# A product of zeros on TensorE behind each group of expert products

## The chip, the cores and the metric

The kernel runs on one NeuronCore of a Trainium2 chip. The metric is the device time of one execution in microseconds (us). The engines are TensorE (PE; PEld is its weight load), VectorE (DVE), ScalarE (ACT), GpSimd (POOL) and SyncE (SP).
## What is computed

One inference step of a hybrid decoder layer, in float32, for 512 prompt tokens and 32 decode tokens (8 sequences of 4). Each token goes through a projection, a causal convolution and an indexer-selected sparse attention, which are merged and normalised. Behind that comes the expert mixer on which this case turns: each token picks 128 of 16,384 experts (8 heads, 16 each), and an expert is one row of 1,024 numbers in `peer_u` and one in `peer_v`.

```python
def peer_ffn(x2, peer_w_query, peer_keys1, peer_keys2, peer_u, peer_v):
    ...
    ts, j = lax.top_k(cand, PEER_TOPK)
    eidx = jnp.take_along_axis(cidx, j, axis=-1)
    g = jax.nn.softmax(ts, axis=-1)
    u = peer_u[eidx]
    v = peer_v[eidx]
    a = jax.nn.gelu(jnp.einsum('nd,nhed->nhe', x2, u).astype(jnp.float32), approximate=False)
    return jnp.einsum('nhe,nhed->nd', (g * a).astype(v.dtype), v)
```

The result is layer-normalised again, `layer_norm(ALPHA * h + f)`. Keys, values and the convolution's state are outputs too.

## The kernel before

The 512 prompt tokens are four tiles of 128 (0 to 3); the 32 decode tokens are a fifth, `S_T`. Each tile passes through a *front* (rotation, transposes, indexer scores, top-k, attention), a *tail* (convolution's output, merge with `w_out`, first norm, queries and keys of the experts, routing) and the *mixer*.

The mixer of a tile works like this. For each of the 128 slots, POOL issues one indirect DMA (line 914) that fetches a `peer_u` row for every token of the tile, 128 rows of 4 KB, into one of 11 places of a ring (8 for the last tile and the decode tile); VectorE multiplies and sums it against the tile's `h` (line 2250) and so frees the place. When the 128 scores are there, ScalarE takes the Gelu and VectorE the product with the gates, and TensorE transposes the weights. Then for each token POOL fetches that token's 128 `peer_v` rows into a place, and TensorE adds them up, weighted (`expert_rows`, line 1828): the weights' column is put into a 128 x 32 matrix that is zero elsewhere, so that the product writes 32 rows of the tile's sum and changes one of them. The sum is `acc` (two banks of 512 columns in PSUM, 128 rows), started from `ALPHA * h` (line 1810); the decode tile's is `wide`.

Tokens are taken in groups: four at a time (a quad) for a tile's first tokens (80, 32 and 32 of tiles 0, 1 and 2), otherwise two (a pair). Token `k` of a quad uses columns 32 `k` to 32 `k` + 31 of TensorE. A group is written as

```python
            for half in range(2):
                for k in range(i, i + count):
                    ...
                    if half:
                        last.then_inc(summed, 1)
```

so the first 512 columns of all its tokens come first, then the second 512, and each token's last product raises `summed`. POOL waits for `summed` (or for `dotted`, for a place that held a `peer_u` block) before it issues the next fetch into that place (`fetch`, line 902). POOL issues the fetches in one fixed order, `FETCHES`: in the middle of the kernel blocks of `peer_u` of one tile alternate with blocks of `peer_v` of the tile before it.

All engines run their instructions in the order in which they were written. That order is a merge: every strand (first and second pass of the input projection, the fronts and tails of the tiles by a hand-written clock, the mixer by the fetch times plus a lag) yields a time, and the earliest strand is written next (`merge`, `run`). So on TensorE groups of expert products stand between pieces of the next tile's front and tail, and a group that waits for its rows holds up whatever is behind it. `zero` is a 128 x 128 piece of the tile `small` that POOL clears at the start; TensorE waits for that before its first product. Before the change nothing else reads it on TensorE.

Of the kernel before, what the change touches and what calls it, by code (L numbers as in the profile page):

```python
# [16 lines left out]
P = 128  # L17
# [44 lines left out]
BLK = 512  # L62
N_BLK = Z_COLS // BLK
BLK_REST = Z_COLS - N_BLK * BLK
PLACES, W_PLACES, END_PLACES = 11, 6, 8
QUAD, N_QUADS, LONE = 32, 4, 2
CONV_PARAMS = CONV_W + 3
QB = 2 * DEC_SEQ
HALF = P // 2
# [9 lines left out]
def _build(nc, io, ctx):  # L79
# [18 lines left out]
    def sb(name, cols, parts=P, dt=F32):  # L98
        return ctx.enter_context(nc.sbuf_tensor(name, [parts, cols], dt))
# [5 lines left out]
    ident = sb("ident_s", P)  # L105
    conv_p = sb("conv_p", CC * CONV_PARAMS)
    rope = sb("rope_s", 2 * ROPE_DIM)
# [103 lines left out]
    zero = small[:, 816:944]  # L211
# [190 lines left out]
    S_T = N_TILES  # L402
# [155 lines left out]
    def tokens(v):  # L558

        return N_SAMPLE if v == S_T else P  # L560
# [5 lines left out]
    def sums_before(v):  # L566

        return v * P
# [5 lines left out]
    def homes():  # L574

        last, landed, age, order = [None] * PLACES, [0] * PLACES, [0] * PLACES, None
        n_free, n_end = 3 * P // 4, [f for _, f in FETCHES].index(("v", LAST, 0))
        for n, (_, f) in enumerate(FETCHES):
            if n < n_free:
                place = W_PLACES + n % (PLACES - W_PLACES)  # L580
            elif n < n_end:
                place = (n - n_free) % PLACES
            else:
                order = order or sorted(range(END_PLACES), key=lambda p: age[p])
                place = order[(n - n_end) % END_PLACES]
            landed[place] += 16
            yield f, (place, landed[place], last[place])
            last[place], age[place] = f, n
# [303 lines left out]
    def _(pool):  # L892
# [9 lines left out]
        def fetch(f, table, numbers):  # L902

            place, _, previous = HOMES[f]
            if previous:
                kind, tile, number = previous
                if kind == "u":
                    pool.wait_ge(dotted, dots_before(tile) + number + 1)
                else:
                    pool.wait_ge(summed, sums_before(tile) + number + 1)  # L910
            elif place < W_PLACES:
                pool.wait_ge(projected_b, N_TARGETS * N_HALVES)
            offs = bass.IndirectOffsetOnAxis(ap=numbers, axis=0)
            nc.gpsimd.indirect_dma_start(ring[:, place, :], None, table, offs).then_inc(row_in[place], 16)  # L914
# [423 lines left out]
    def _(pe):  # L1338
# [451 lines left out]
        def weights_T(v):  # L1790
# [21 lines left out]
                                        skip_group_check=True)  # L1812
            last.then_inc(h_added, 1)

        def expert_rows(v, i, count):

            acc_v = wide if v == S_T else acc
            m = i // N_QUADS
            quad = sums_before(v) // N_QUADS + m
            for k in range(i, i + count):  # L1820
                place, landed, _ = HOMES["v", v, k]
                pe.wait_ge(row_in[place], landed)
            if i % N_QUADS == 0:
                pe.wait_ge(diag_ready, quad + 1)
            for half in range(2):
                for k in range(i, i + count):
                    j, place = k % N_QUADS, HOMES["v", v, k][0]
                    last = nc.tensor.matmul(acc_v[QUAD * j:QUAD * (j + 1), half * BLK:(half + 1) * BLK],  # L1828
                                            lone[:, quad % LONE, j, QUAD - 1 - m:2 * QUAD - 1 - m],
                                            ring[:, place, half * BLK:(half + 1) * BLK], start=False,  # L1830
                                            stop=(m == tokens(v) // N_QUADS - 1), skip_group_check=True)
                    if half:
                        last.then_inc(summed, 1)

        def mixer():

            for at, table, tile, number in uses():
                yield at
                if table == "u" and (tile, number) == (S_T, 0):
                    indices_T(S_T, N_SAMPLE)  # L1840
                if table == "v":
                    if number == 0:
                        weights_T(tile)
                    count = rows_at_once(tile, number)
                    if number % count == count - 1:
                        expert_rows(tile, number - count + 1, count)
# [563 lines left out]
```

## Time and profile before

| | |
|---|---|
| median of 3 runs | 2016.91 us (2011.84 to 2020.65) |
| profiled execution, span | 2084.5 us |
| TensorE (PE) busy | 1425.9 us, 68% |
| VectorE busy | 1266.9 us, 61% |
| POOL busy | 1220.6 us, 59% |
| ScalarE busy | 380.1 us, 18% |
| mean granted clock | 0.826 |
| read from HBM | 668.88 MB, 327 GB/s over the span with the writes |

The span is the time from the first to the last instruction of one execution under the profiler; it is longer than the runs without it. A *stretch* below is a part of the span, in us from its start. DMA share is the mean busy share of the 16 DMA engines; packets overlap, so it can read slightly above 1. Idle time of an engine is put down to what released it: "issue" means that the profile shows nothing it waited for.

### The profile page before, as it was taken

Reading aid. Unit: us, or ns where it says so; the run is one execution under the profiler, and the core shown is the slowest. Engines: PE = TensorE matmul, PEld = TensorE weight load, DVE = VectorE, ACT = ScalarE, POOL = GpSimd, SP = SyncE. Lnnn points to the kernel's source line nnn. Section 1 sums busy time; section 2 is a strip of 40 time slices with the busy share of each in tenths; the row PEclk is TensorE's granted clock in tenths of the full one; section 3 lists DMA queues with packets and bytes.
Section 4 is the critical chain, followed back from the end, with each engine's and each line's share of the span. In section 5 each row is a group of like instructions: output and inputs, shape, how many; then the busy total and the mean of one; then the engine's idle time right before and its main releaser. Section 6 shows DMA issues by size and latency. Waiting matters only on the chain.

```text
span 2084.5 us, 19393 instructions
## 1 busy us (share of the span) xinstructions
PE 1425.9 (68%) x6117; PEld 576.6 (28%) x6117; DVE 1266.9 (61%) x2968; ACT 380.1 (18%) x1029; POOL 1220.6 (59%) x1107
## 2 busy tenths in 40 slices
PE   7899999877864866675577876655443355876335
PEld 3554444433411234351122432311100011221001
DVE  4429955871187597948649666477399974121341
ACT  1510111472100641110045220100100011100000
POOL 1004454675567568757656777567666665456774
PEclk9999999988977965787788879878766577899769
DMA  8728999988999878979988999899999979999997
GB/s 301 317 91 303 325 350 370 321 280 307 343 348 371 332 256 300 376 277 372 370 323 309 328 354 347 290 367 365 381 345 325 365 275 383 370 324 364 335 349 291
DMA packets 207458, 682.73 MB, mean 328 GB/s; under 512 B 26902, under 2 KB 54934, under 8 KB 200788
## 3 DMA queue, kind: packets, MB, share of 16 engines
q0 software_dynamic: 157376, 581.67, 76.1%
q1 hardware_dynamic: 42971, 90.66, 12.2%
q10 hardware_dynamic: 7008, 9.17, 1.2%
q8 instruction: 49, 0.80, 0.2%
q14 instruction: 54, 0.43, 0.1%
HBM read 668.88 MB, written 12.94 MB: 327 GB/s over the span
## 4 chain that ended last, share of the span: by engine, by line
PE 31%; POOL 16%; DVE 16%; issue 14%; DMA 9%; SPq 7%; another core or an unknown queue 3%; ACT 3%; ACTq 0%; POOLq 0%; DVEq 0%
POOL rings L914 16%; PE acc L1388 6%; PE acc L1828 6%; DVE rings L2250 6%; DMA rings<-peer_v,late 5%; PE wide L1388 3%; PE wide L1412 3%; DVE small L1893 3%; SPq L715 2%; SPq L723 2%; DMA rings<-peer_u,late 2%; PE wide L1561 2%; DVE uah L1896 2%; PE acc L1355 2%
## 5 line engine op out<-in xcount | busy, mean ns | idle before, releaser
L914 POOL DMA_INDIRECT rings<-peer_u,late x544 | 648.4, 1192 | 445.1 <-DVE late L2250 150.7
L1828 PE MATMUL acc<-rings,z_stages 128*32 128x512 f32 x2048 | 527.9, 744 | 440.2 <-DMA rings<-peer_v,late 218.7
L914 POOL DMA_INDIRECT rings<-peer_v,late x544 | 563.7, 1036 | 321.4 <-issue 144.5
L2250 DVE CUSTOM_DVE_ANT_0 rings<-rings,uah 128x1024 f32<-128x1024 f32 x288 | 346.9, 1223 | 180.4 <-DMA rings<-peer_u,late 158.9
L2250 DVE CUSTOM_DVE_ANT_0 rings<-rings,late 128x1024 f32<-128x1024 f32 x256 | 308.4, 1223 | 121.2 <-DMA rings<-peer_u,late 108.4
L1828 PEld LDWEIGHTS acc<-rings,z_stages 128*32 128x32 f32 x2048 | 111.3, 125 | 801.9 <-issue 796.3
L1388 PE MATMUL acc<-rings 128*128 128x512 f32 (+1 forms) x352 | 147.3, 569 | 0.4 <-DMA rings<-w_in 0.4
L1301 ACT COPY z_stages<-late 128x4 f32<-128x4 f32 x136 | 26.0, 197 | 519.5 <-PE acc L1828 243.1
L1675 PE MATMUL wide<-keep,soft_score 128*128 128x64 f32 x320 | 61.3, 350 | 40.0 <-ACT soft_score L1120 34.1
L1561 PE MATMUL wide<-zt,ident_s 128*128 128x512 f32 x122 | 73.0, 694 | 19.4 <-ACT zt L1051 18.2
L1388 PEld LDWEIGHTS acc<-rings 128*128 128x128 f32 x352 | 62.5, 190 | 70.1 <-issue 68.9
L1051 ACT ACTIVATE zt<-uah,conv_p 128x128 f32<-128x128 f32 x244 | 76.7, 389 | 27.4 <-PE wide L1561 23.6
L1355 PE MATMUL acc<-rings 128*128 128x512 f32 (+2 forms) x176 | 68.5, 537 | 15.6 <-DMA small<-quarter 12.8
L1675 PEld LDWEIGHTS wide<-keep,soft_score 128*128 128x128 f32 x320 | 54.5, 255 | 77.0 <-ACT soft_score L1120 59.7
L1388 PE MATMUL wide<-rings,uah 128*128 128x512 f32 (+1 forms) x176 | 74.4, 564 | 0.0
L2018 DVE MAX8 uah<-zt 128x8 f32<-128x128 f32 x68 | 19.6, 288 | 89.9 <-PE bank L1532 44.7
L1532 PE MATMUL bank<-uah,w_query_s 128*128 128x128 f32 x512 | 65.3, 289 | 2.3 <-ACT uah L1078 2.1
L1532 PEld LDWEIGHTS bank<-uah,w_query_s 128*128 128x128 f32 x512 | 62.6, 203 | 11.5 <-issue 8.1
L1412 PE MATMUL wide<-w_out_s,uah 128*128 128x512 f32 x128 | 62.3, 640 | 1.3 <-issue 0.7
L1105 ACT ACTIVATE soft_score<-soft_score,small 128x128 f32<-128x128 f32 (+3 forms) x64 | 35.6, 557 | 122.1 <-DVE small L2115 106.3
L1644 PE MATMUL bank<-keep,queries 64*128 64x128 f32 (+3 forms) x128 | 57.1, 587 | 0.0
L1561 PE MATMUL wide<-z_stages,ident_s 128*128 128x512 f32 x64 | 37.9, 677 | 22.7 <-ACT z_stages L1051 18.5
(298 smaller groups left out, 1571.6 us busy)
## 6 DMA issues: line engine op xcount, KB each, us to landing
rings<-w_in SPq DMA_DIRECT2D x36, 1024.0 KB, 7.3
rings<-peer_u,late POOLq DMA_INDIRECT x544
rings<-peer_v,late POOLq DMA_INDIRECT x544
z_rows<-z_stages ACTq DMA_DIRECT2D x30, 256.0 KB
soft_score<-ln SPq DMA_DIRECT2D x6, 1024.0 KB
zt<-z_rows SPq DMA_DIRECT2D x2, 2596.0 KB
w_out_s<-w_out POOLq DMA_DIRECT2D x1, 4096.0 KB, 16.9
w_query_s<-w_query POOLq DMA_DIRECT2D x1, 4096.0 KB, 14.1
```

What stands on the lines that cost most here:

```text
L914: nc.gpsimd.indirect_dma_start(ring[:, place, :], None, table, offs).then_inc(row_in[place], 16)
L1051: last = nc.scalar.activation(scaled_of(t, k)[:, c, :], uT3[:, c, k:k + P], ACT.Copy, scale=cp[:, c, k:k + 1])
L1355: last = nc.tensor.matmul(acc[:, i % 2 * BLK + lo:i % 2 * BLK + hi], xT_0[:, k, :], w[:, c, :], start=(k == 0), stop=(k == KC - 1))
L1388: last = nc.tensor.matmul(z_bank[j][:, 0:width], x[j][:, m, :], w[:, c, :], **flags)
L1412: last = nc.tensor.matmul(dst[0:n, half * BLK:(half + 1) * BLK], lhs[:, c, 0:n], rhs[:, c, half * BLK:(half + 1) * BLK], start=(c == 0), s ...
L1532: last = nc.tensor.matmul(s_bank[hd // 4][:, hd % 4 * P:(hd % 4 + 1) * P], wqu[:, c, hd * PEER_DQ:(hd + 1) * PEER_DQ], aT3[:, c, :], start ...
L1561: nc.tensor.matmul(wide[:, BLK:], ident[:, :], scaled_of(t, k).rearrange("p c n -> p (c n)"), start=(k == 0), stop=(k == CONV_W - 1), skip ...
L1644: last = nc.tensor.matmul(s_bank[g % 2][:, k * seen:(k + 1) * seen], qT3[half_rows[h % 2], h // 2, :], kT3[half_rows[h % 2], h // (N_HEADS ...
L1675: last = nc.tensor.matmul(wide[:, o * HEAD_DIM:(o + 1) * HEAD_DIM], pt2[:, g % 2, at * P:(at + 1) * P], v3[:, j, kv * HEAD_DIM:(kv + 1) * ...
L1828: last = nc.tensor.matmul(acc_v[QUAD * j:QUAD * (j + 1), half * BLK:(half + 1) * BLK], lone[:, quad % LONE, j, QUAD - 1 - m:2 * QUAD - 1 - m],
L1893: chain.link(V.max(top, values))
L2250: V.tensor_tensor_reduce(out=ring[:, place, :], in0=ring[:, place, :], in1=h, scale=1.0, scalar=0.0, op0=ALU.mult, op1=ALU.add, accum_out= ...
```

## The change

A new function `keep_awake` issues one product whose stationary operand is the 128 x 128 zeros and whose moving operand is the same zeros read four times (512 columns). It accumulates into the first 512 columns of the tile's sum, all 128 rows, so it adds zero to each. `expert_rows` calls it at its end, for the four prompt tiles only and not behind a tile's last group.

```diff
+IDLE_PRODUCTS = 1
...
+        def keep_awake(acc_v):
+
+            nothing = zero.unsqueeze(1).to_broadcast([P, BLK // P, P])
+            for _ in range(IDLE_PRODUCTS):
+                nc.tensor.matmul(acc_v[:, 0:BLK], zero, nothing, start=False, stop=False, skip_group_check=True)
+
         def expert_rows(v, i, count):
...
                     if half:
                         last.then_inc(summed, 1)
+            if v < S_T and i + count < tokens(v):
+                keep_awake(acc_v)
```

The first place is on TensorE in the tail of tile 1, with quads of tile 0 between its pieces. In these rows the line, the operation, the written and read tiles, the tile's shape and a count stand; 1828 (1835 after the change) is the expert group, 1471 the transposes of tile 1's normalised rows, 1532 the products with `w_query_s`, 1412 those with `w_out_s`. Before:

```order
L1412 MATMUL wide<-w_out_s,uah 128x512 x2
L1828 MATMUL acc<-rings,z_stages 32x512 x8
L1471 MATMUL bank<-ident_s,uah 128x128 x8
L1828 MATMUL acc<-rings,z_stages 32x512 x8
L1532 MATMUL bank<-uah,w_query_s 128x128 x12
```

After:

```order
L1413 MATMUL wide<-w_out_s,uah 128x512 x2
L1835 MATMUL acc<-rings,z_stages 32x512 x8
L1820 MATMUL acc<-small 128x512
L1472 MATMUL bank<-ident_s,uah 128x128 x8
L1835 MATMUL acc<-rings,z_stages 32x512 x8
L1820 MATMUL acc<-small 128x512
L1533 MATMUL bank<-uah,w_query_s 128x128 x12
```

The new product (line 1820) stands between each quad and the next piece of the tail; the order of the rest is as it was.

The second place is on TensorE near the end, where pairs of tile 3 stand between the pieces of the decode tile's tail (line 1422, products with `w_out_s`; line 1429, transposes). Before:

```order
L1828 MATMUL acc<-rings,z_stages 32x512 x28
L1429 MATMUL bank<-ident_s,zt 128x128 x2
L1828 MATMUL acc<-rings,z_stages 32x512 x4
L1422 MATMUL wide<-w_out_s,uah 32x256 x20
L1828 MATMUL acc<-rings,z_stages 32x512 x4
L1422 MATMUL wide<-w_out_s,uah 32x256 x12
```

After, from the last of those seven pairs on:

```order
L1835 MATMUL acc<-rings,z_stages 32x512 x4
L1820 MATMUL acc<-small 128x512
L1430 MATMUL bank<-ident_s,zt 128x128 x2
L1835 MATMUL acc<-rings,z_stages 32x512 x4
L1820 MATMUL acc<-small 128x512
L1423 MATMUL wide<-w_out_s,uah 32x256 x20
```

The seven pairs in a row (28 products) are seven times a pair and a product of 128 columns, and each piece of the decode tail now follows such a product instead of a pair.

## Rows read from the trace of the kernel before

**Rows 1.** The page: span, and groups of line 914 and line 1828.

```profile
span 2084.5 us, 19393 instructions
...
L914 POOL DMA_INDIRECT rings<-peer_u,late x544 | 648.4, 1192 | 445.1 <-DVE late L2250 150.7
L1828 PE MATMUL acc<-rings,z_stages 128*32 128x512 f32 x2048 | 527.9, 744 | 440.2 <-DMA rings<-peer_v,late 218.7
L914 POOL DMA_INDIRECT rings<-peer_v,late x544 | 563.7, 1036 | 321.4 <-issue 144.5
```

**Rows 2.** Waits of POOL: line, releaser, us in total, times, longest.

```profile
POOL rings L914 <- PE acc L1828: 197.1, 82, 12.0
POOL rings L914 <- DVE late L2250: 176.3, 84, 6.8
```

**Rows 3.** Stretches: all engines' busy us, granted clock (PEclk), DMA share, GB/s.

```profile
core 0: us, PE busy (x) PEld busy (x) DVE busy (x) ACT busy (x) POOL busy (x), PEclk, DMA share, GB/s
480.00:580.00 100.00, 82.69 (x517) 39.29 (x516) 20.45 (x56) 16.28 (x35) 61.15 (x64) 0.95 0.91 334
680.00:720.00 40.00, 36.73 (x122) 11.63 (x120) 20.76 (x41) 24.82 (x73) 21.49 (x21) 0.96 0.87 322
1510.00:1680.00 170.00, 61.07 (x200) 13.47 (x196) 164.71 (x246) 8.52 (x23) 106.18 (x96) 0.61 0.94 341
1790.00:1880.00 90.00, 64.11 (x429) 22.64 (x423) 23.18 (x84) 11.12 (x37) 47.82 (x51) 0.92 0.97 350
```

**Rows 4.** Stretches, line 1828 alone: its busy us and records, clock, DMA.

```profile
480.00:580.00 100.00, 36.20 (x272) 8.13 (x272) 0.95 0.91 334
680.00:720.00 40.00, 13.88 (x56) 2.85 (x53) 0.96 0.87 322
900.00:930.00 30.00, 8.83 (x64) 1.97 (x64) 0.83 0.60 220
955.00:1015.00 60.00, 33.97 (x112) 7.15 (x112) 0.84 0.98 365
1062.00:1100.00 38.00, 7.05 (x24) 1.28 (x24) 0.87 0.69 256
1320.00:1350.00 30.00, 9.60 (x64) 2.40 (x64) 0.72 0.68 246
1350.00:1500.00 150.00, 76.30 (x264) 15.77 (x264) 0.75 1.02 367
1790.00:1880.00 90.00, 49.96 (x214) 11.88 (x208) 0.92 0.97 350
1880.00:1955.00 75.00, 49.51 (x208) 11.73 (x204) 1.00 0.97 358
```

**Rows 5.** TensorE's timeline: start, us, line, form, records, idle time before.

```profile
476.60 3.66 PE L1810 MATMUL acc<-late 128*128 128x512 f32 x4 [0.50 <-ACT late L1293]
...
572.24 1.93 PE L1828 MATMUL acc<-rings,z_stages 128*32 128x512 f32 x16
...
1948.71 1.91 PE L1828 MATMUL acc<-rings,z_stages 128*32 128x512 f32 x8 [0.60 <-issue]
...
2030.52 1.95 PE L1810 MATMUL wide<-late 128*128 128x512 f32 x4 [0.79 <-ACT late L1293]
```

**Rows 6.** POOL's timeline: fetches that waited for an expert group.

```profile
709.40 0.94 POOL L914 DMA_INDIRECT rings<-peer_u,late  x1 [5.11 <-PE acc L1828]
...
1040.31 0.94 POOL L914 DMA_INDIRECT rings<-peer_u,late  x1 [4.67 <-PE acc L1828]
...
1081.55 0.94 POOL L914 DMA_INDIRECT rings<-peer_u,late  x1 [10.68 <-PE acc L1828]
```

**Rows 7.** TensorE's timeline: pairs that had queued up, in the last tile.

```profile
1789.13 5.57 PE L1828 MATMUL acc<-rings,z_stages 128*32 128x512 f32 x32
...
2008.41 7.02 PE L1828 MATMUL acc<-rings,z_stages 128*32 128x512 f32 x24 [55.02 <-DMA rings<-peer_v,late]
```

**Rows 8.** TensorE's timeline: work at half clock, and the same at full.

```profile
1036.54 5.51 PE L1828 MATMUL acc<-rings,z_stages 128*32 128x512 f32 x16 [8.13 <-DMA rings<-peer_v,late]
...
1074.02 2.07 PE L1561 MATMUL wide<-zt,ident_s 128*128 128x512 f32 x2
...
1083.32 1.13 PE L1561 MATMUL wide<-zt,ident_s 128*128 128x512 f32 x2
```

## The prediction

> **What bounds the kernel now.** I read the page first, for its largest groups. From the tiles' routing on, the kernel fetches blocks of 128 table rows through POOL, one indirect DMA each, 544 for either table, and TensorE adds up those of peer_v (line 1828, 2,048 records for the four tiles: two records to a product, 8 to a pair of tokens, 16 to a quad) [rows 1]. So the next thing to read is what POOL, the engine that feeds this DMA queue, waits for: 197.1 us for line 1828 to free a ring place, 176.3 us for VectorE's dot products [rows 2]. An idle TensorE costs nothing; a late group costs what POOL waits for it, if the DMA engines then have nothing queued.
>
> The stretches show where that is. From 955 to 1015 us, and from 1350 to 1500, expert pairs and dot products alternate; DMA is at 0.98 and 1.02 while TensorE runs at a clock of 0.84 and 0.75 [rows 4]: its speed decides nothing there. From 1510 to 1680 VectorE is busy 164.71 of 170 us and sets the pace [rows 3]. But at the seams between tiles DMA falls to 0.60 (900 to 930), 0.69 (1062 to 1100) and 0.68 (1320 to 1350) [rows 4], and TensorE is well filled from 480 to 580 (82.69 of 100 us) and nearly full from 680 to 720 (36.73 of 40 us) [rows 3], where expert groups stand between the pieces of the next tile's tail or front. From 1790 to 1955 the last tile's pairs run, at first beside the decode attention.
>
> **The change part by part.** It adds 216 products and moves nothing: the four tiles have 44, 56, 56 and 64 groups (20, 8, 8 and 0 quads, the rest pairs), and the last of each tile gets none. No wait and no DMA is added. The signals that free ring places are on the group's own products, ahead of the new one, so a group's own release isn't late; what is late is whatever follows on TensorE.
>
> *Price of one.* The nearest row is line 1810: two products of 128 by 512 columns, 1.95 us at full clock and 3.66 us at half [rows 5]. So 0.98 us warm at most (I use 0.95, since the two share the end of the pipe) and 1.83 us cold. A quad takes 1.93 us and a pair 1.91 us [rows 5], since their 32-column products run side by side; the new product takes the whole width and runs beside nothing.
>
> *Where it is covered.* In the mixed stretches (14 pairs in 60 us from 955, 33 in 150 us from 1350 [rows 4]) a pair comes every 4.3 us or more, the product fits into the gap, and DMA is full: 0. From 1510 to 1680 VectorE covers it: 0.
>
> *Where it lies on the path.*
> - 480 to 580: 272 records, 17 quads [rows 4], 16.2 us of products into 17.3 us of idle time [rows 3]. The bounds are 0 and 16 us late, for the tail that routes tile 1 and so opens POOL's next fetches. A gap takes a product in only if it stands right behind a group; I take a third, +5.
> - 680 to 720: 56 records, 7 pairs [rows 4], 6.7 us into 3.3 us of idle time [rows 3]: at least 3.4 us of front work late. POOL already waits 5.11 us for a pair there [rows 6]: +3.
> - The seams, 900 to 930 (4 quads), 1062 to 1100 (3 pairs; POOL waits 10.68 us [rows 6]) and 1320 to 1350 (4 quads) [rows 4]: two products each stand ahead of the group that POOL waits for, 1.9 us warm, 3.7 cold. +2 each, +6.
> - 1790 to 1880: 214 records, 27 pairs [rows 4], 25.7 us of products into 25.9 us of idle time [rows 3]. Besides, four pairs that had queued up ran in 5.57 us instead of 4 x 1.91 = 7.6 [rows 7], as the two pairs of a quad use different columns; a full-width product between them ends that, 2 us more. The bounds are 0 (DMA is at 0.97) and 28 us. I take +5, nearer to the low end, as a full DMA queue forgives a late release.
> - 1880 to 1955: 208 records, 26 pairs [rows 4]; 26 x (1.91 + 0.95) = 74.4 us in a stretch of 75. TensorE becomes as full as the DMA engines: between 0 and 8 (a tenth), +2.
> - 2008: three pairs that came together took 7.02 us [rows 7]; two products between them are 1.9 to 3.7 us, which later gaps take back in part: +1.
>
> The sum is +22 us.
>
> *What the clock gives back.* From 1880 to 1955, with a pair every 2.9 us, 1.00 was granted; from 955 to 1015, with one every 4.3 us, 0.84 [rows 4]. The product makes the second stretch more like the first, so I expect a higher clock in the mixed stretches. It is worth time only where cold work holds POOL: at 1040.31 POOL waits 4.67 us [rows 6] behind two pairs that took 5.51 us instead of 3.82 [rows 8], 1.7 us; and from 1070 to 1081, ahead of the 10.68 us, the front's products run at 2.07 us instead of 1.13 [rows 8], four of them and then a pair, some 4.7 us in all. So between 0 and -6.4; I take -5, near the full amount, since more than these two places are of the kind.
>
> Against that -5 stands the Trainium skill, page "TensorE: Matmul & The Clock Gate", section "Loop structure matters more than you think": products that each follow a wait for a DMA run cold. The new product stands ahead of the wait and leaves the wait where it is; by this rule the clock gives nothing, the sum stays +22 and the time is 2038 us. The trace agrees for a long wait: behind 8.13 us of it the two pairs of 5.51 us ran [rows 8].
>
> So +22 - 5 = +17 us on the profiled span of 2084.5 us [rows 1]. That execution is longer than the runs (median 2016.91); at 2016.91 / 2084.5 = 0.968 it is +16 us: **2033 us**.
>
> **The rivals.**
> 1. *It disappears* (2007 to 2027 us). For it: POOL waits as long for VectorE as for TensorE [rows 2], and with DMA at 0.97 to 1.02 a release that is 1 us late meets a queue that isn't dry. The terms up to 1350 are then half as large and those from 1790 on are 0: 14 / 2 - 5 = +2, 2019 us. Against it: at the seams, with DMA at 0.60 to 0.69, nothing covers a late group.
> 2. *Faster.* The clock stays up through the seams, so that tails and fronts themselves are quicker. The three seams leave the DMA engines idle for 0.40 x 30 + 0.31 x 38 + 0.32 x 30 = 33 us [rows 4]; a third of it won is -11, with -6 from above and +6 for what is full and warm already: -11, 2006 us. It decides once the granted clock of all three seams (0.83, 0.87, 0.72 [rows 4]) is above 0.95. The Trainium skill (the same page, section "What's actually happening") has the low clock as the default that activity releases, which speaks for this rival; rows 4 agree in that the full stretches stand at 0.95 to 1.00. Against it: the long gaps at the seams are waits for other engines, and no product of zeros is queued in them.
> 3. *Much slower.* TensorE becomes the bound of the last tile: 28 + 8 + 4 from 1790 on instead of 8, the rest as above: +22 - 8 + 40 - 5 = +49, 2064 us. It decides if POOL's waits for line 1828 there add up to the products' own time.
> That the product doesn't raise the clock at all (so doesn't do what its name says) costs the cold price at the seams, +5, and the 5 us: +27, 2043 us. This lies within the forecast's case.
>
> **How the numbers follow.** Forecast (2027 to 2045 us): 0.42. Rival 1: 0.30. Rival 2: 0.16. Rival 3: 0.12. 0.5% is 10 us, about what a measurement of this kernel can tell from no change; so faster 0.16, same 0.30, slower 0.54. The range runs from 2005 to 2056 us: half of rival 2 and two thirds of rival 3 are left out, 0.16. The likeliest sign alone would be 2027 to 2056.
>
> **What would show it.** Right: a mean granted clock of 0.9 or more in the mixed stretches, while they are hardly shorter; POOL's wait for line 1828 above 197 us; the last tile's pairs beside the decode attention longer, with TensorE busy above 0.9 of that stretch; tile 1's first fetches some 5 us later. Wrong: POOL's wait for line 1828 falls, or DMA at the seams rises above 0.75 (rival 2); or no stage moves by more than 2 us (rival 1).

## The result, and the profile after

The changed kernel takes 2053.29 us (median; 2045.12 to 2056.03) beside 2014.38 us (2006.97 to 2020.65) for the kernel before, a ratio of 1.0198 [1.017, 1.0226]: **39 us slower**. The direction was forecast and the time lies in the range; of the size, +16, it is more than double.

The execution whose rows stand ahead of the prediction was a long one of its kernel, 2084.5 us against runs of 2007 to 2021. So the kernel before was profiled again (e0 below, a span of 2018.2 us), and everything after is compared with that trace. The span is not longer than the run without the profiler, as was said ahead of the prediction: runs are about 1.9 us longer than their spans. Lines have moved: 1820 is the product of zeros, 1835 the expert group (1828 before), 915 POOL's fetch (914).

The page of the changed kernel: the span, TensorE's busy time, and the groups that answer to [rows 1] (line, engine, operation, count, then busy us, mean ns, idle us before and its releaser).

```profile
span 2043.3 us, 20257 instructions
...
PE 1580.5 (77%) x6549; PEld 623.7 (31%) x6549; DVE 1266.0 (62%) x2968; ACT 378.6 (19%) x1029; POOL 1213.2 (59%) x1107
...
PE 42%; DVE 19%; POOL 13%; DMA 13%; issue 7%; ACT 3%; SPq 2%; ACTq 0%; POOLq 0%; DVEq 0%
...
L915 POOL DMA_INDIRECT rings<-peer_v,late x544 | 567.0, 1042 | 294.4 <-PE acc L1835 134.3
L1835 PE MATMUL acc<-rings,z_stages 128*32 128x512 f32 x2048 | 481.6, 672 | 275.9 <-DMA rings<-peer_v,late 169.6
...
L1820 PE MATMUL acc<-small 128*128 128x512 f32 x432 | 258.3, 681 | 0.0
```

216 products, two records each, keep TensorE busy for 258.3 us. The expert groups themselves have become quicker (524.2 us in e0, 481.6 now), as the mean clock rose: 0.884, against 0.826 in the long execution and 0.836 in e0. Most of POOL's idle time ahead of fetches of peer_v was put down to "issue" before [rows 1], and is put down to the expert group now. The 42% of PE is its share of the chain that ended last.

POOL's waits for expert groups, over the whole span and from 1751 us (the fetch that stands at 1743 us in e0) to 1921, in the changed kernel (us in total, times, longest):

```profile
POOL rings L915 <- PE acc L1835: 217.0, 127, 10.4
...
POOL rings L915 <- PE acc L1835: 61.4, 50, 4.9
```

and in e0, the second row over the same fetches (1743 to 1899 us):

```profile
POOL rings L914 <- PE acc L1828: 177.7, 109, 10.5
...
POOL rings L914 <- PE acc L1828: 38.9, 28, 4.5
```

217.0 against 177.7 is 39.3 us more, and more than half of it, 22.5 us, falls to the last tile. That this equals the 39 us of the medians is chance: the two spans are only 25 us apart, and a wait is not a loss one for one. The stretches say why POOL waits. First the changed kernel: tile 1's tail with tile 0's quads, a mixed stretch, and two of the last tile (length, then busy time of PE, PEld, DVE, ACT, POOL, granted clock, DMA share, GB/s).

```profile
456.00:592.00 136.00, 115.08 (x637) 54.81 (x636) 40.49 (x115) 26.19 (x62) 77.97 (x79) 0.90 0.87 318
950.00:1056.00 106.00, 76.38 (x253) 19.85 (x250) 73.75 (x204) 9.06 (x20) 76.67 (x73) 0.92 1.00 390
...
1784.00:1845.00 61.00, 57.90 (x332) 17.00 (x331) 18.87 (x77) 3.81 (x18) 30.75 (x33) 0.97 0.90 293
1845.00:1915.00 70.00, 70.00 (x243) 16.38 (x244) 2.69 (x9) 3.89 (x14) 45.01 (x49) 1.00 0.97 356
```

Then e0, from the same fetch to the same fetch:

```profile
455.00:581.00 126.00, 99.32 (x588) 47.85 (x590) 39.23 (x111) 26.02 (x61) 78.40 (x78) 0.85 0.91 342
935.00:1042.00 107.00, 61.13 (x211) 14.44 (x208) 73.78 (x204) 9.24 (x21) 80.70 (x73) 0.81 0.99 382
...
1774.00:1827.00 53.00, 37.95 (x303) 13.75 (x300) 19.02 (x77) 3.82 (x18) 30.51 (x33) 0.94 0.98 339
1827.00:1893.00 66.00, 46.56 (x194) 11.15 (x191) 2.57 (x9) 3.89 (x14) 45.56 (x50) 0.97 0.99 382
```

Tile 1's tail is 10 us longer. The mixed stretch has a clock of 0.92 instead of 0.81 and is 1 us shorter, with DMA full in both. In the last tile 53 us have become 61 and 66 have become 70: TensorE is busy for 70.00 of 70 us, and it is now the DMA engines, at 0.90 and 0.97 instead of 0.98 and 0.99, that wait.

### The profile page after: what moved, and what is told of

Same layout as the page of the kernel before. It is cut to its first block, busy times and chain, and to the rows that moved or that the text cites. A ratio compares the mean times of both kernels' runs of the same rounds, so it can differ in the third digit from the quotient of the medians.

```text
span 2043.3 us, 20257 instructions
## 1 busy us (share of the span) xinstructions
PE 1580.5 (77%) x6549; PEld 623.7 (31%) x6549; DVE 1266.0 (62%) x2968; ACT 378.6 (19%) x1029; POOL 1213.2 (59%) x1107
## 4 chain that ended last, share of the span: by engine, by line
PE 42%; DVE 19%; POOL 13%; DMA 13%; issue 7%; ACT 3%; SPq 2%; ACTq 0%; POOLq 0%; DVEq 0%
POOL rings L915 13%; PE acc L1835 11%; DMA rings<-peer_v,late 8%; PE acc L1389 7%; DVE rings L2259 6%; PE acc L1820 5%; PE wide L1389 3%; PE bank L1533 3%; DVE small L1902 3%; PE wide L1413 2%; DMA rings<-peer_u,late 2%; DVE uah L1905 2%; PE acc L1356 2%; PE wide L1562 2%; DVE conv_acc L2102 1%
## 5 line engine op out<-in xcount | busy, mean ns | idle before, releaser
L915 POOL DMA_INDIRECT rings<-peer_u,late x544 | 637.7, 1172 | 436.2 <-DVE late L2259 146.2
L915 POOL DMA_INDIRECT rings<-peer_v,late x544 | 567.0, 1042 | 294.4 <-PE acc L1835 134.3
L1835 PE MATMUL acc<-rings,z_stages 128*32 128x512 f32 x2048 | 481.6, 672 | 275.9 <-DMA rings<-peer_v,late 169.6
L1835 PEld LDWEIGHTS acc<-rings,z_stages 128*32 128x32 f32 x2048 | 100.6, 117 | 577.4 <-issue 571.2
L1820 PE MATMUL acc<-small 128*128 128x512 f32 x432 | 258.3, 681 | 0.0
L1820 PEld LDWEIGHTS acc<-small 128*128 128x128 f32 x432 | 69.6, 203 | 210.2 <-issue 210.2
L1676 PE MATMUL wide<-keep,soft_score 128*128 128x64 f32 x320 | 57.0, 332 | 34.9 <-ACT soft_score L1121 34.9
L1389 PEld LDWEIGHTS acc<-rings 128*128 128x128 f32 x352 | 62.6, 190 | 69.5 <-issue 69.5
L1389 PE MATMUL wide<-rings,uah 128*128 128x512 f32 (+1 forms) x176 | 74.4, 565 | 0.0
```

What stands on the lines that cost most here:

```text
L1389: last = nc.tensor.matmul(z_bank[j][:, 0:width], x[j][:, m, :], w[:, c, :], **flags)
L1676: last = nc.tensor.matmul(wide[:, o * HEAD_DIM:(o + 1) * HEAD_DIM], pt2[:, g % 2, at * P:(at + 1) * P], v3[:, j, kv * HEAD_DIM:(kv + 1) * ...
L1820: nc.tensor.matmul(acc_v[:, 0:BLK], zero, nothing, start=False, stop=False, skip_group_check=True)
```

## The experiments

Unless said otherwise an edit is made to the changed kernel; the diffs show its core. Times are medians, with the ratio to runs of the kernel before on the same chip. For the traces a table helps: how many us later than in e0 POOL starts its k-th fetch of table rows (the first being 0; 128 is the first of peer_v, 896 lies in the last tile). It is worked out from POOL's timelines. Single executions of one kernel differ by some 9 us either way (e0's runs: 2002.48 to 2021.50), so steps within a line count, and the level at its end counts little.

| kernel | 128 | 208 | 288 | 512 | 896 | 960 | 1087 |
|---|---|---|---|---|---|---|---|
| changed, 216 products | 1 | 11 | 14 | 16 | 10 | 17 | 25 |
| e1, tiles 0 to 2 | -1 | 8 | 12 | 20 | 21 | 18 | 13 |
| e2, tile 3 | 2 | 3 | 6 | 4 | 4 | 16 | 23 |
| e5, 32 columns wide | -2 | 10 | 14 | 19 | 14 | 16 | 11 |
| e3, quarter of the stream | -1 | 2 | 6 | 10 | 13 | 18 | 13 |
| e9, quads of tile 0 | 2 | 12 | 10 | 11 | 11 | 10 | 5 |
| e6, mixed pairs | -2 | 1 | 3 | 0 | -4 | -7 | -10 |
| e16, tile 0 and mixed pairs | 0 | 12 | 15 | 8 | 4 | 0 | 3 |

**e0: the kernel before, once more.** No edit.

> The kernel before, unchanged, once more, for a trace of an ordinary execution: the profiled span of 2084.5 us was 67 us longer than the median of its runs, while the changed kernel's profiled span of 2043.3 us was shorter than its median. If the long span came from the execution and not from the profiler, the span is now 2005 to 2020 us and the ratio to the runs of before is 1.000 within 0.003; if the profiler lengthens this kernel, the span is 2075 us or more again. Which stages are then shorter than in the first trace tells whether the bounds that the prediction took from it were right.

2013.40 us, ratio 1.0006 [0.9984, 1.0029]; span 2018.2 us. So the long trace was one long execution, and not what the profiler does to this kernel. It was longer than e0 nearly from the first peer_v fetches on: 9 us later at fetch 208, 30 at 512, 49 at 896, 68 at the end. At the seam that [rows 4] show with DMA at 0.68 (1320 to 1350 us, 30 us), e0 needs 18 us for the same fetches and has 1.00:

```profile
1287.00:1305.00 18.00, 10.62 (x76) 3.91 (x80) 10.59 (x36) 3.06 (x8) 12.59 (x14) 0.91 1.00 367
```

### Where the loss is: tile 3 against the others

e1 leaves the products out of tile 3, e2 has them there alone (153 and 63 of the 216).

```diff
-            if v < S_T and i + count < tokens(v):
+            if v < LAST and i + count < tokens(v):     # e1
+            if v == LAST and i + count < tokens(v):    # e2
```

> The product of zeros behind the groups of tiles 0, 1 and 2 only (153 of the 216). Theory of the prediction (a share from each dense stretch; 14 of its 22 us before the last tile, 5 given back by the clock): with the measured loss of 39 us scaled alike, +15 to +28 us against the kernel before. Rival, TensorE becomes the bound of the last tile and all the loss arises there: 0 to +6 us. Second rival, a loss everywhere in proportion to the count of products (0.18 us each): +27 us.

> The product of zeros behind the groups of tile 3 only (63 of the 216). Theory of the prediction: +8 to +20 us. Rival, the last tile is where TensorE becomes the bound: +30 to +40 us, with POOL's waits for the expert groups between 1720 and 1960 us longer by as much. Second rival, in proportion to the count: +11 us.

e1: 2031.25 us, 1.0100 [1.0068, 1.0132], **+20 us**. e2: 2034.52 us, 1.0106 [1.0072, 1.0141], **+21 us**. The two add up to the whole, and half of the loss lies in the last tile, of which the prediction had 8 of 22. In the table e2's delay comes behind fetch 896, e1's ahead of it.

### Why the last tile loses: the pitch of the pairs

TensorE's timeline of e0 in the last tile (start, us, line, form, records, idle time before):

```profile
1865.93 1.91 PE L1828 MATMUL acc<-rings,z_stages 128*32 128x512 f32 x8 [0.69 <-DMA rings<-peer_v,late]
1868.46 1.91 PE L1828 MATMUL acc<-rings,z_stages 128*32 128x512 f32 x8 [0.61 <-issue]
1871.05 1.91 PE L1828 MATMUL acc<-rings,z_stages 128*32 128x512 f32 x8 [0.69 <-DMA rings<-peer_v,late]
```

and of e2:

```profile
1846.63 1.91 PE L1835 MATMUL acc<-rings,z_stages 128*32 128x512 f32 x8
1848.47 1.12 PE L1820 MATMUL acc<-small 128*128 128x512 f32 x2
1849.52 1.91 PE L1835 MATMUL acc<-rings,z_stages 128*32 128x512 f32 x8
1851.36 1.12 PE L1820 MATMUL acc<-small 128*128 128x512 f32 x2
1852.42 1.91 PE L1835 MATMUL acc<-rings,z_stages 128*32 128x512 f32 x8
```

In e0 a pair starts here every 2.56 us (5.12 us over two), at the pace of the fetches, with 0.6 to 0.7 us idle behind it. In e2 a pair occupies 1.84 us up to the product and the product 1.06 up to the next pair: 2.90 us, with no idle time. A gap of 0.65 us cannot hold 1.06. 63 products times (2.90 - 2.56) is 21 us, as much as e2's loss. Two edits test this sum, one larger and one smaller.

That the total agrees is in part luck, for not all pairs of e0 come 2.56 us apart. The starts of tile 3's 64 pairs on TensorE's timelines give the tile's three parts (the first lies beside the decode attention, the third behind the fetches for the decode tile's scores), in us:

| from pair to pair | without products in tile 3 (e0, e1, e6, e9, e10, e12, e14, e16) | changed | e2 | e13 | e5 | e3 |
|---|---|---|---|---|---|---|
| 4 to 31 | 86.6 to 90.5, mean 88.4 | 99.2 | 101.2 | 120.7 | 92.3 | 90.9 |
| 31 to 56 | 65.5 to 69.5, mean 66.8 | 72.4 | 72.4 | 93.9 | 65.5 | 66.6 |
| 57 to 64 | 18.6 to 20.2, mean 19.2 | 23.0 | 21.9 | 27.6 | 19.4 | 18.6 |

In the second part the mean pitch is 2.67 us without products, and 25 x (2.90 - 2.67) = 6 us are lost, as measured (72.4 - 66.8). More is lost in the first part, 13 us in e2, where TensorE has the decode tile's products to do as well. Its idle time there was 24.7 us in e0 and is 6.6 in e2:

```profile
1741.00:1829.00 88.00, 63.26 (x435) 22.32 (x431) 26.37 (x93) 11.19 (x37) 48.59 (x52) 0.92 0.99 363
...
1745.00:1847.00 102.00, 95.38 (x491) 28.09 (x490) 26.50 (x93) 11.44 (x37) 49.89 (x53) 0.98 0.90 315
```

Against the means e2 loses 12.8, 5.6 and 2.7 us in the three parts, 21 us in all.

**e13: two products per pair, tile 3 alone.**

```diff
-IDLE_PRODUCTS = 1
+IDLE_PRODUCTS = 2
...
-            if v < S_T and i + count < tokens(v):
+            if v == LAST and i + count < tokens(v):
```

> Two products of zeros behind each group of tile 3 (126), none elsewhere. Theory, TensorE is the bound of the last tile: a pair and two products are 1.84 + 2 x 1.06 = 3.96 us, so some 46 pairs from the decode attention's end on come 1.06 us later each than with one product, and earlier ones in part: +65 to +85 us in all. Rival, loss in proportion to the dose (one product cost 22 us): +44 us.

2088.22 us, 1.0389 [1.0351, 1.0426], **+76 to +78 us**. Its timeline:

```profile
1867.44 1.91 PE L1835 MATMUL acc<-rings,z_stages 128*32 128x512 f32 x8
1869.28 1.98 PE L1820 MATMUL acc<-small 128*128 128x512 f32 x4
1871.20 1.91 PE L1835 MATMUL acc<-rings,z_stages 128*32 128x512 f32 x8
```

A pair every 3.76 us: 63 x (3.76 - 2.56) = 76 us. (The 3.96 of the expectation counted the second product in full; behind the first it takes 0.86.) Double the products cost 3.6 times as much, since the first 0.72 us of each pitch (2.56 - 1.84) are free. By parts it is 2.5, 4.8 and 3.1 times: such free time lies behind the pairs that stand alone, in the second part, above all. In its stretch from 1860 to 1950 us DMA falls to 0.82:

```profile
1860.00:1950.00 90.00, 90.00 (x289) 25.25 (x288) 0.47 (x3) 2.18 (x11) 44.81 (x49) 1.00 0.82 278
```

So TensorE is what bounds the last tile here.

**e5: the product 32 columns wide**, on the columns of the group's last token, all 216.

```diff
-                nc.tensor.matmul(acc_v[:, 0:BLK], zero, nothing, start=False, stop=False, skip_group_check=True)
+                nc.tensor.matmul(acc_v[QUAD * j:QUAD * (j + 1), 0:BLK], zero[:, 0:QUAD], nothing, start=False,
+                                 stop=False, skip_group_check=True)
...
-                keep_awake(acc_v)
+                keep_awake(acc_v, (i + count - 1) % N_QUADS)
```

> The same 216 products of 512 moving columns, but 32 instead of 128 stationary columns wide: those of the group's last token, so that the next pair, which uses other columns, can run beside it. Theory that the last tile's loss is TensorE's time (a pair and a product 2.90 us apart where the rows come every 2.8): the pairs of the last tile come at the pace of their rows again, and the loss there (about 20 us) falls to 0 to 6; behind quads, all four of whose columns are in use, the loss of 480 to 590 us stays in part; in all +5 to +20 us. Rival, every further product costs its time in order whatever its width: +35 to +45 us.

2030.34 us, 1.0097 [1.0056, 1.0138], +20 us. TensorE's timeline in the last tile:

```profile
1848.90 1.91 PE L1836 MATMUL acc<-rings,z_stages 128*32 128x512 f32 x8
1850.65 1.02 PE L1820 MATMUL acc<-small 128*32 128x512 f32 x2
1851.41 1.91 PE L1836 MATMUL acc<-rings,z_stages 128*32 128x512 f32 x8
1853.15 1.02 PE L1820 MATMUL acc<-small 128*32 128x512 f32 x2
1854.00 1.91 PE L1836 MATMUL acc<-rings,z_stages 128*32 128x512 f32 x8
```

The next pair starts at 1851.41, 0.26 us ahead of the end of the product (1850.65 + 1.02), as it uses other columns. The pitch is 2.55 us, that of e0, and behind fetch 896 the delay grows no more (14, 16, 11). By the table of parts 4 us are still lost in the first, and none behind it. It is the time for which the product has the whole engine to itself that the last tile pays for. The loss of the first three tiles stays: e5's +20 is e1's.

This bears on the Trainium skill, page "TensorEngine Tiling (Array Packing)", section "Key Properties", by which changing the tiling mode drains TensorE. The rows agree: behind 32 columns the next pair starts 0.17 to 0.26 us ahead of the product's end, behind 128 columns 0.07. They don't tell such a drain from the plain conflict that a 128-column product uses the next pair's columns as well.

**e3: a quarter of the streaming**, 128 moving columns instead of 512, all 216.

```diff
-                nc.tensor.matmul(acc_v[:, 0:BLK], zero, nothing, start=False, stop=False, skip_group_check=True)
+                nc.tensor.matmul(acc_v[:, 0:P], zero, zero, start=False, stop=False, skip_group_check=True)
```

> The same 216 products with 128 instead of 512 moving columns: each takes about a quarter (0.25 us instead of 0.95 at full clock), with the same weight load of 128 columns and the same place in the order. Theory, what is lost is the product's time on TensorE: a quarter of the loss, +5 to +15 us. Rival, what is lost comes with the full-width product as such (pairs that can no longer run beside each other, a weight load that can't be loaded ahead): +25 to +39 us. If the clock is what the product buys, it should be granted lower than 0.885 here.

2027.64 us, 1.0064 [1.0030, 1.0098], +13 to +16 us: a third of the loss or a little more for a quarter of the columns. In the last tile a product now takes 0.42 us up to the next pair, at most 0.49 by its record:

```profile
1838.91 0.49 PE L1819 MATMUL acc<-small 128*128 128x128 f32 x2
1839.33 1.91 PE L1834 MATMUL acc<-rings,z_stages 128*32 128x512 f32 x8
```

1.84 + 0.42 = 2.26 is below 2.56, and the delay at the end is what it was at fetch 896 (13, with 18 at fetch 960). By the table of parts 2 or 3 us are lost in the first, and none behind it. That agrees with the sum above; most of the remaining loss, like e5's, is older than the last tile.

### Where the first three tiles lose: parts of e1

**e9: behind the quads of tile 0 only**, 20 products. **e14: tiles 1 and 2 without their mixed pairs**, 74 products.

```diff
-            if v < S_T and i + count < tokens(v):
+            if v == 0 and i < EARLY_V[0]:              # e9
+            if v in (1, 2) and not EARLY_V[v] <= i < EARLY_V[v] + 36 and i + count < tokens(v):   # e14
```

> The product of zeros only behind the 20 quads of tile 0, which stand between the pieces of the tail of tile 1 from 480 to 590 us. Theory, these products lie on the path of tile 1's routing: the fetch that opens tile 1 comes 8 to 10 us later and the kernel is 8 to 10 us slower. Rival, the delay is taken back by later gaps: 0 to +3 us. Second rival, in proportion to the count: +4 us.

> The product of zeros behind those groups of tiles 1 and 2 that are not mixed with dot products one to two: the 16 quads at the seams and the pairs between the pieces of the next tile's front and the decode front (74 of the 216). Theory, what tiles 0 to 2 lose (+20 us) is the sum of tile 0's quads (+6), the mixed pairs (-5) and these: +14 to +20 us, in steps near 900 us and 1060 us. Rival, these are covered and the parts don't add up: 0 to +5 us.

e9: 2021.46 us, 1.0028 [1.0002, 1.0054], **+6 us**. The timeline of the changed kernel shows the place, tile 1's tail:

```profile
546.61 1.93 PE L1835 MATMUL acc<-rings,z_stages 128*32 128x512 f32 x16
548.46 1.12 PE L1820 MATMUL acc<-small 128*128 128x512 f32 x2
549.42 2.84 PE L1533 MATMUL bank<-uah,w_query_s 128*128 128x128 f32 x24
552.19 1.92 PE L1835 MATMUL acc<-rings,z_stages 128*32 128x512 f32 x16
```

Each product puts the next piece of the tail 0.96 us later (548.46 to 549.42), as was assumed, and there is no idle time between: ten or so of the 20 would make the 10 us by which the tail and fetch 208 come late, the others going into gaps. Some 4 of these 10 us are won back in the times.

e14: 2019.61 us, 1.0045 [1.0021, 1.0069], **+9 us**, below the 14 to 20 of the one expectation and above the 0 to 5 of the other.

**e6, e10, e12: behind the mixed pairs only** (54 of tiles 0 to 2), at full width, at 32 columns as in e5, and twice at full width.

```diff
-            if v < S_T and i + count < tokens(v):
+            if v < LAST and EARLY_V[v] <= i < EARLY_V[v] + 36:
```

> The product of zeros only behind the 18 pairs each of tiles 0, 1 and 2 that alternate with dot products (54 of the 216), where I took it to be covered; none behind the quads, none in the last tile. Theory: the granted clock of these stretches rises from about 0.8 to 0.9 or more and the time stays within 4 us of the kernel before, as DMA is full there. Rival, loss in proportion to the count (0.19 us each): +10 us. Second rival, the higher clock is worth time: -5 us or better, which would be a kernel faster than both.

> As in the run with products behind the mixed pairs only (-5 us), but 32 columns wide. Theory that the gain there is the clock's: the clock stays as high as with the wide product, and the gain stays (-3 to -8 us). Rival, the width matters to what the throttle grants: a clock of 0.84 as in the kernel before, and 0 us.

> As in the run with products behind the mixed pairs only (-5 us), but two products each. Theory, the clock is all but full there already and the gaps still take the second product: -2 to -8 us. Rival, the second product fills the gaps (1.84 + 2.12 us of 4.3) and holds up pairs whose rows have landed: +5 us or more.

e6: 2010.53 us, 0.9975 [0.9953, 0.9997], -5 us. e10: 2011.79 us, 1.0001 [0.9981, 1.0020]. e12: 2011.18 us, 0.9996 [0.9975, 1.0017]. Three mixed stretches of e6:

```profile
590.00:669.00 79.00, 55.51 (x170) 13.31 (x170) 64.82 (x198) 4.06 (x10) 58.58 (x55) 0.89 0.99 379
930.00:1036.00 106.00, 68.59 (x238) 17.20 (x232) 74.00 (x209) 8.18 (x19) 80.23 (x74) 0.94 0.99 380
1335.00:1431.00 96.00, 64.10 (x196) 15.29 (x197) 65.44 (x182) 5.20 (x14) 69.25 (x66) 0.89 1.04 383
```

The first and the third in e0 (the second stands above, 935 to 1042 us):

```profile
590.00:669.00 79.00, 43.04 (x136) 8.98 (x132) 63.83 (x193) 4.05 (x10) 60.14 (x55) 0.76 0.99 372
1340.00:1436.00 96.00, 51.99 (x168) 10.74 (x164) 65.76 (x183) 5.28 (x14) 67.77 (x65) 0.83 1.04 383
```

The clock rises from 0.76, 0.81 and 0.83 to 0.89, 0.94 and 0.89, and the stretches take 79, 106 and 96 us; in e0 they take 79, 107 and 96. In these stretches, where DMA is at 0.99 to 1.04, a warmer TensorE is worth at most 1 us. e6 is the only kernel of all that came out ahead of the kernel before, by an interval that ends just short of 1; its two relatives, with about the same mean clock in their profiled executions (0.858 and 0.859, e6 0.864), don't repeat it. I put the gain at 0 to 5 us.

**e16: e6 and all of tile 0**, 79 products: e1 without those of e14. It asks why e9, e14 and e6 (+6, +9, -5) make 10 us and e1 20.

```diff
-            if v < S_T and i + count < tokens(v):
+            if v < LAST and (v == 0 or EARLY_V[v] <= i < EARLY_V[v] + 36) and i + count < tokens(v):
```

> 79 of the 216 products: all 43 of tile 0 and the mixed pairs of tiles 1 and 2, which is what e1_tiles_0_to_2 has without the 74 of e14_rest_of_tiles_1_2. What is open is why e1 lost 20 us while its parts run alone lost 5.6 (quads of tile 0), 9 (rest of tiles 1 and 2) and -5 (mixed pairs), +10 in all. Theory that the parts add up and e1's +20 is the scatter of its interval: -5 + 5.6 + about 0 to 2 for five more pairs of tile 0, so 2010 to 2020 us, ratio 0.998 to 1.003. Rival, that a delay won early is made larger by products behind it: half or more of the missing 10 us is here, 2021 us or more, ratio 1.005 to 1.006. In the trace POOL's fetch 192 comes some 9 us later than without the change; by the theory 6 us of that are won back by fetch 672, as in e6_mixed_only; by the rival it stays at 9 or grows.

2024.13 us, 1.0064 [1.0037, 1.0091], **+13 us**: the time that the rival gives, and with e14's +9 it makes up e1's 20. Of the 13, e9's quads are 6. The rest lies in what e16 has beyond e9, the mixed pairs and the last five products of tile 0, which the expectation put at 0 to 2. These five stand in the stretch that [rows 3] show nearly full (680 to 720 us), and there the traces have a step: from fetch 280 to 288 the delay grows by 2.1 us in e16, e1 and the changed kernel, which have them, and by 0.0 in e2, e6, e9, e10, e12, e13 and e14, which don't. (The wider steps of the table, from 208 to 288, scatter: e2 grows by 3 there without a product.) That would be 6 + 2 + 0 = 8, within the interval [7, 18] of the 13. The rival's own mechanism isn't shown: in the profiled execution the delay shrank again from 15 to 8 us by fetch 512. Whether mixed products cost anything once tile 0 is late stays open; the intervals of e6 and e16 leave some 5 us undecided.

## Why the prediction was right in sign and wrong in size

Forecast +22 and -5; here is each term beside what was measured.

| term | taken | measured |
|---|---|---|
| tile 1's tail, 480 to 580 | +5 | +6 (e9) |
| 680 to 720 | +3 | +2 (step in the traces) |
| seams | +6 | +9 at most (e14, which holds all three of them and the rest of tiles 1 and 2) |
| last tile, 1790 to the end | +5 +2 +1 = +8 | +21 (e2; its parts 13, 6 and 3) |
| what the clock gives back | -5 | -5, 0, 0 (e6, e10, e12): -2 as a mean |

The right column gives 6 + 2 + 9 + 21 - 2 = 36, beside the 39 measured.

**What failed is the last tile's term**, 8 us instead of 21, and with it 13 of the 22 us that were missing. All three of its parts were too small: +5, +2 and +1 measured 11 to 13, 6 and 3 to 4 (the changed kernel and e2, by the table of parts). From 1880 to 1955 the sum set 26 x 2.86 = 74.4 us against 75 and concluded that there was room: but those 75 us were of the long execution, in which the pitch was 2.88 us. In e0 the same 26 pairs take 70 us:

```profile
1829.00:1899.00 70.00, 50.16 (x208) 12.20 (x208) 0.78 (x5) 2.88 (x13) 48.69 (x52) 0.98 0.99 385
```

26 x 2.90 is 75.4, so 5 us are lost there alone. The largest error is the part from 1790 to 1880, where I took 5 of 28, "as a full DMA queue forgives a late release". Nothing was forgiven where every pitch was longer than that of the fetches: each delay was added to the one before, and POOL waited 0.72 us ahead of every second fetch (in e0 0.30 to 0.42), as in the changed kernel's timeline, here from the second part:

```profile
1861.95 0.94 POOL L915 DMA_INDIRECT rings<-peer_v,late  x1 [0.72 <-PE acc L1835]
1863.19 0.94 POOL L915 DMA_INDIRECT rings<-peer_v,late  x1 [0.30 <-issue]
1864.85 0.94 POOL L915 DMA_INDIRECT rings<-peer_v,late  x1 [0.72 <-PE acc L1835]
```

What would have shown it stood in [rows 5]: 0.60 us idle ahead of a pair at 1948.71 us. This gap is shorter than the price of 0.95, and the comparison should have been made per pair, not by the sum of idle time in a stretch: 25.7 us of products into 25.9 of idle time seemed to fit, and some half of them did.

**Rival 3 had the mechanism**, TensorE as the bound of the last tile, and charged it 40 us: 28 + 8 + 4, the upper bounds, where 13 + 6 + 3 were measured. The idle time that was there was free. Its sign, POOL's waits for line 1828 there growing by the products' own time, came by a third: 22.5 us, against 63 x 1.06 = 67.

**The price** was 0.95 us: 0.96 ahead of a full-width piece (e9's place), 1.06 between pairs. In the sum of the pitches that is 0.1 of the 0.34 us by which a pair is late, 6 of the 21.

**Why it is slower at all** went as argued: in tile 1's tail and in the last tile the product runs where nothing covers it (e9, e2); in the mixed stretches it is hidden (e6). The four signs came: a clock of 0.90 to 0.96 in the mixed stretches at the same length, POOL's wait for the group 217.0 us, the last tile's stretches longer with TensorE at 0.95 and 1.00 of them, and tile 1's first fetches late (fetch 208: 11 us, where I had some 5). A sign of being wrong came with them: DMA at the seams, which the prediction read at 0.60, 0.69 and 0.68 with 0.75 as the mark of rival 2, is at 0.81, 0.74 and 1.00 in the changed kernel. But e0 has 0.87, 0.86 and 1.00, so against an ordinary execution the products raised it nowhere and lowered it at two seams.

**The clock term.** The Trainium skill, page "TensorE: Matmul & The Clock Gate", section "Loop structure matters more than you think", says that products which each stand behind a long wait for a DMA run cold, and was taken to speak for no gain. That reading failed in its premise: with a product behind each pair TensorE's idle time in the mixed stretch of 107 us fell from 46 to 30 us, and the granted clock rose from 0.81 to 0.92. The outcome was no gain all the same, for another reason: DMA was full there. So the -5 was right as an upper end and wrong as the value (that e6 alone gave it is luck, as far as the runs tell), as was the view that "more than these two places are of the kind".

**Rival 2** (faster through the seams) decides at a clock above 0.95 at all three. They were at 1.00, 1.00 and 0.93 after, and at 1.00, 1.00 and 0.91 in e0 already: the cold seams, too, were the long execution's.

**Rival 1** (it disappears) fell with e1 and e2.

## What to carry to other kernels

Before filling idle time, set the price of the filler against the single gap in which it must stand, and against the pitch that the bound resource keeps: what is above it was paid here at each repetition, with the DMA engines at 0.99 before. Work that keeps an engine's clock up paid nothing where another resource set the pace, and the granted clock by itself is no gain. Where the profiled execution is 3% longer than the runs, its pitches and seams are not those of the runs: the headroom read off it was 5 us too large in a stretch of 75.

## What the hardware showed that I had not expected

- Three queued pairs of 32-column products took 3.74 us together in e0 (1741.22 us), 1.25 each; with a product of 128 columns between, a pair takes 1.84 us and the product 1.06, so that the filler costs not only itself but the overlap of its neighbours. With 32 columns it cost 0.76 to 0.85 us up to the next pair. The three pairs in e0:

```profile
1741.22 3.74 PE L1828 MATMUL acc<-rings,z_stages 128*32 128x512 f32 x24
```

- 216 short products raised the mean clock of the profiled execution from 0.836 to 0.884, and the 54 of the mixed pairs alone to 0.864, with three stretches of mixed work at most 1 us shorter.
- One execution of the same kernel can be 66 us longer than another (2084.5 us beside 2018.2), with emptier seams: DMA at 0.60 and 0.69 in the first two, where e0 has 0.87 and 0.86.
